# Router logits from column quarters, with moved work in the scan, output and last stages

### What is the reference?

```python
# scan, chunks of 32, per head and direction
cum = jnp.cumsum(gc, axis=2)
o = (jnp.einsum('bhts,bhsv->bhtv', scores, vc)
     + jnp.einsum('bhtk,bhkv->bhtv', qc * jnp.exp(cum), S))
S = (jnp.exp(last[:, :, 0, :])[..., None] * S
     + jnp.einsum('bhsk,bhsv->bhkv', kc * jnp.exp(last - cum), vc))
...
o = (o_f + o_b).transpose(0, 2, 1, 3)
o = rms_norm(o, norm_g).reshape(B, L, HGRN_WIDTH) * jax.nn.silu(og)
merged = jax.nn.sigmoid(ga) * (y_a @ w_branch_a) + jax.nn.sigmoid(gb) * (y_b @ w_branch_b)
x = x + gate1 * (merged @ w_out)
h2 = rms_norm(x, norm2) * (1 + scale2) + shift2
logits = hf @ w_router + b_router          # 1024 -> 32, float32
top_v, top_i = lax.top_k(logits, TOP_K)    # 4 of 32, softmax over them
x = x + gate2 * moe_ffn(h2, ...)
y = rms_norm(x, final_norm)
```

### What was edited?

In the scan `exponents` goes from VectorE to GpSimd, where it stands between the qx and qh products, with the scan instruction replaced by a few adds, and the kh product goes from GpSimd to VectorE. In the output stage the sum of the two directions goes from GpSimd to VectorE. In the merge the 32 router columns of each of eight k-slices stand in one of four column quarters of the array and the transposed tokens stream; a copy by ScalarE and one product with a 0/1 matrix (`fold`) add the quarters up. In the last stage the residual tiles 0 to 15 and the constant rows are loaded at the end of the expert stage, into buffers that the experts have done with, and there are four buffers.

```diff
+                def exponents(j, u):
+                    s = j * 2 + u
+                    for r in range(2):
+                        pool.wait_ge(cum_ready[r], s + 2)
+                    add = lambda out, a, b, op=ALU.add: nc.gpsimd.tensor_tensor(out, a, b, op)
+                    rh = lambda t: t.rearrange("p r h c -> p (r h) c")
+                    X, e, to = cross(sx), rh(ends[:]), rh(four(sx, IN))
+                    last = [at(ex[r], LAST[r], r) for r in range(2)]
+                    for r in range(2):
+                        add(ends[:, r], mids[:, r], last[r])
+                        add(X[:, r, :, 0:7:3], mids[:, r, :, 1:CPT], last[r][:, :, 0:3])
+                    pool.drain()
+                    nc.gpsimd.tensor_copy(to[:, :, 0:1], e[:, :, 0:1])
+                    add(to[:, :, 1:2], e[:, :, 0:1], e[:, :, 1:2])
+                    add(to[:, :, 3:4], e[:, :, 2:3], e[:, :, 3:4])
+                    add(rh(X[:, :, :, 4:5]), rh(X[:, :, :, 3:4]), rh(X[:, :, :, 6:7]))
+                    pool.drain()
+                    add(to[:, :, 2:3], to[:, :, 1:2], e[:, :, 2:3])
+                    add(to[:, :, 3:4], to[:, :, 1:2], to[:, :, 3:4])
+                    add(rh(X[:, :, :, 1:3]), rh(X[:, :, :, 3:5]), rh(X[:, :, :, 0:1]).to_broadcast([P, 2 * HEADS, 2]))
+                    pool.drain()
+                    for r in range(2):
+                        add(four(sx, QS)[:, r], four(sx, IN)[:, r], last[r], ALU.subtract)
+                    pool.drain()
+                    add(rh(four(sx, KE)), to[:, :, CPT - 1:CPT].to_broadcast([P, 2 * HEADS, CPT]), rh(four(sx, QS)),
+                        ALU.subtract).then_inc(sx_ready, 1)
...
                     for r in range(2):
                         pool.wait_ge(qk_ready[r], s + 3)
-                        pool.wait_ge(tr_ready[r], s + 1)
-                        scaled(chunks(kh[r]), chunks(kt[r]), factor(four(fac[:, u], KE), r, 0, CPT), CPT).then_inc(kh_ready[r], 1)
-                    for r in range(2):
...
                             ins = scaled(qx[r][:, :, slot:slot + n], later(c), factor(cross(fac[:, u]), r, 3 * c - 3, n), n)
                             slot += n
                         ins.then_inc(qx_ready[r], 1)
+                    if nxt:
+                        exponents(*nxt)
                     for r in range(2):
                         pool.wait_ge(o_ready[r], s + 1)
                         scaled(chunks(qh[r]), chunks(qt[r]), factor(four(fac[:, u], QS), r, 0, CPT), CPT).then_inc(qh_ready[r], 1)
...
                     s = j * 2 + u
+                    if not isinstance(s, int) or s:
+                        dve.wait_ge(sx_ready, s)
...
-                def exponents(j, u):
-                    s = j * 2 + u
-                    if not isinstance(s, int) or s:
-                        dve.wait_ge(fac_ready, s)
-                    for r in range(2):
-                        nc.vector.tensor_copy(lm[:, r], at(ex[r], LAST[r], r))
-                    dve.drain()
-                    nc.vector.tensor_tensor(ends[:], mids[:], lm[:], ALU.add)
-                    X = cross(sx)
-                    for r in range(2):
-                        nc.vector.tensor_tensor(X[:, r, :, 0:7:3], mids[:, r, :, 1:CPT], lm[:, r, :, 0:3], ALU.add)
-                    dve.drain()
-                    nc.vector.tensor_tensor_scan(sx[:, IN:IN + 32], head0[:], ends[:].rearrange("p r h c -> p (r h c)"), 0.0, ALU.mult, ALU.add)
-                    dve.drain()
-                    nc.vector.tensor_tensor(sx[:, QS:QS + 32], sx[:, IN:IN + 32], lm[:].rearrange("p r h c -> p (r h c)"), ALU.subtract)
-                    dve.drain()
-                    rh = lambda t: t.rearrange("p r h c -> p (r h) c")
-                    nc.vector.tensor_tensor(rh(four(sx, KE)), rh(four(sx, IN)[:, :, :, CPT - 1:CPT]).to_broadcast([P, 2 * HEADS, CPT]),
-                                            rh(four(sx, QS)), ALU.subtract)
-                    nc.vector.tensor_tensor(rh(X[:, :, :, 4:5]), rh(X[:, :, :, 3:4]), rh(X[:, :, :, 6:7]), ALU.add)
-                    dve.drain()
-                    nc.vector.tensor_tensor(rh(X[:, :, :, 1:3]), rh(X[:, :, :, 3:5]), rh(X[:, :, :, 0:1]).to_broadcast([P, 2 * HEADS, 2]),
-                                            ALU.add).then_inc(sx_ready, 1)
...
                 def queries_keys(j, u):
...
                         nc.vector.scalar_tensor_tensor(kt[r][:], e2[r][:], MOST, km[r][:], ALU.min, ALU.mult).then_inc(qk_ready[r], 1)
+                    dve.drain()
+                    dve.wait_ge(fac_ready, s + 1)
+                    for r in range(2):
+                        dve.wait_ge(tr_ready[r], s + 1)
+                        v = four(fac[:, u], KE)[:, r]
+                        v = v if r == 0 else v[:, :, ::-1]
+                        nc.vector.tensor_tensor(chunks(kh[r]), chunks(kt[r]), v.unsqueeze(3).to_broadcast([P, HEADS, CPT, CHUNK]),
+                                                ALU.mult).then_inc(kh_ready[r], 1)
...
                     s = j * 2 + u
                     if nxt:
                         sums(*nxt)
-                        exponents(*nxt)
                     state(s, u)
...
-                def total_of(t):
-                    nc.gpsimd.tensor_tensor(total[:, t], total[:, t], other[:, t], ALU.add).then_inc(sum_ready, 1)
...
-                        total_of(t + 3)
...
+                def total_of(t):
+                    nc.vector.tensor_tensor(total[:, t], total[:, t], other[:, t], ALU.add).then_inc(sum_ready, 1)
...
                 def scale(t):
...
                 for t in range(NT):
+                    if t + 3 < NT:
+                        total_of(t + 3)
...
+                def part_copy(t):
+                    act.wait_ge(part_ready, t + 1)
+                    nc.scalar.copy(part[:], pt[:, 0:P]).then_inc(part_sb, 1)
...
+                def partial(t):
+                    pe.wait_ge(hT_ready, t + 2)
+                    for i in range(KD // 4):
+                        for j in range(4):
+                            k = 4 * i + j
+                            mm = nc.tensor.matmul(pt[32 * j:32 * j + 32, 0:P], wr[:, k], hT[:, k], start=(i == 0), stop=(i == KD // 4 - 1))
+                    mm.then_inc(part_ready, 1)
                 def logits(t):
-                    pe.wait_ge(hT_ready, t + 2)
-                    for k in range(KD):
-                        mm = nc.tensor.matmul(pt[:, 0:E], hT[:, k], wr[:, k], start=(k == 0), stop=(k == KD - 1))
-                    mm.then_inc(lg_ready, 1)
...
+                    pe.wait_ge(part_sb, t + 1)
+                    nc.tensor.matmul(pt[:, 512:512 + E], part[:], fold[:], start=True, stop=True).then_inc(lg_ready, 1)
+                def branches(n, m, b, between=None):
...
                     pe.wait_ge(br_used, n * 4 + m + 1)
                     for half in range(2):
+                        if half and between:
+                            between()
                         cols = bass.ts(2 * m + half, P)
...
                     branches(n, 0, b)
                     if i is not None:
-                        logits(t - 2)
-                    branches(n, 1, b)
+                        partial(t - 2)
+                    branches(n, 1, b, (lambda: logits(t - 2)) if i is not None else None)
                     if i is not None:
...
                     for c in range(2):
                         if c and i is not None:
-                            logits(t - 1)
+                            partial(t - 1)
                         pe.wait_ge(po_used, t + c + 1)
                         for k in range(KD):
+                            if k == 2 and c and i is not None:
+                                logits(t - 1)
                             if k % 2 == 0:
                                 pe.wait_ge(ml_ready, n * 4 + k // 2 + 2)
...
+                for v in range(2):
+                    sp.dma_start(keep["g2"][:, v], mrows[v, 3].partition_broadcast(P)).then_inc(held_in, 16)
+                sp.dma_start(keep["fn"][:], io["final_norm"].partition_broadcast(P)).then_inc(held_in, 16)
+                for i in range(HELD // 2):
+                    sp.wait_ge(wl_ready, E * CHUNKS + min(i, RING - 1) + 1)
+                    sp.dma_start(x1_pair(keep, i), io["x1"][bass.ts(i, 2 * P), :].rearrange("(c p) d -> p c d", p=P)).then_inc(held_in, 16)
+                sp.wait_ge(held_in, 16 * (3 + HELD // 2))
...
+HELD = 16
+def x1_pair(keep, i):
+    if i < RING:
+        return keep["raw"][:, i].rearrange("p (c d) -> p c d", c=2)
+    t = keep["w1a_h" if i < RING + 2 else "w1a_l"][:, 0].rearrange("p k h n -> p (k h n)").bitcast(F32)
+    return t[:, i % 2 * 2 * D:i % 2 * 2 * D + 2 * D].rearrange("p (c d) -> p c d", c=2)
...
+                    sp.dma_start(r[:, t % BUF], io["ffn"][t * P:(t + 1) * P, :]).then_inc(r_in[t % BUF], 16)
+                for t in range(BUF):
                     load(t)
```

(92 more changed lines are left out.)

### Where does the old version spend its time?

One profiled execution on the slowest core, in us unless ns is written; L12 is line 12 of the kernel. 1 busy time (PEld: TensorE's weight loads), 2 busy tenths in 40 slices (PEclk: granted clock), 3 DMA queues, 4 the chain that ended last, 5 costly groups with the idle time before them and its releaser, 6 DMA issues. The chain is left out here.

```text
span 4801.9 us, 98648 instructions
## 1 busy us (share of the span) xinstructions
PE 4380.0 (91%) x38679; PEld 2817.3 (59%) x38680; DVE 2460.7 (51%) x3095; ACT 1948.5 (41%) x2342; POOL 1062.5 (22%) x1085
## 2 busy tenths in 40 slices
PE   6999999995765999699999999999999999999992
PEld 3444555544754667465666666666666666666661
DVE  5461000006986556656554546664676646446545
ACT  6121222214653111545443545554556545335442
POOL 1000000004662000022222222232223222222223
PEclk7999999997877999799999999999999999999996
DMA  7212222213345443456553546774677646346537
GB/s 290 72 59 72 82 80 75 80 48 105 100 119 186 139 137 114 179 174 223 176 169 105 184 152 232 249 246 145 201 261 250 224 153 217 115 142 195 193 108 256
DMA packets 246124, 756.99 MB, mean 158 GB/s; under 512 B 21376, under 2 KB 111040, under 8 KB 192800
## 3 DMA queue, kind: packets, MB, share of 16 engines
q1 hardware_dynamic: 194944, 595.27, 34.8%
q0 software_dynamic: 48512, 151.28, 12.5%
q10 hardware_dynamic: 2592, 9.44, 0.5%
HBM read 623.50 MB, written 132.42 MB: 157 GB/s over the span
## 5 line engine op out<-in xcount | busy, mean ns | idle before, releaser
L2065 PE MATMUL e_po<-e_w2h,e_aT 128*64 128x512 f16 x5088 | 797.2, 380 | 11.4 <-ACT e_aT L1934 11.2
L2065 PE MATMUL e_pg<-e_w1b_h,e_xT 128*64 128x512 f16 x5088 | 797.8, 380 | 6.8 <-DVE e_w1b_l L1995 6.6
L2065 PE MATMUL e_pg<-e_w1a_h,e_xT 128*64 128x512 f16 x5088 | 796.7, 380 | 4.0 <-ACT e_xT L1938 2.5
L1894 POOL DMA_INDIRECT ffn<-e_out,e_dcur x159 | 330.4, 2078 | 1143.0 <-ACT e_out L1945 846.1
L597 PE MATMUL p_acc<-hT_hi,p_wh 128*128 128x512 f16 (+1 forms) x1440 | 516.1, 358 | 9.6 <-DVE p_wl L488 9.6
L2065 PE MATMUL e_pg<-e_w1b_l,e_xT 128*64 128x512 f16 x2544 | 521.7, 380 | 0.0
L2065 PE MATMUL e_po<-e_w2l,e_aT 128*64 128x512 f16 x2544 | 521.5, 380 | 0.0
L2065 PE MATMUL e_pg<-e_w1a_l,e_xT 128*64 128x512 f16 x2544 | 521.3, 380 | 0.0
L598 PE MATMUL p_acc<-hT_lo,p_wh 128*128 128x512 f16 (+1 forms) x1440 | 516.0, 358 | 0.0
L599 PE MATMUL p_acc<-hT_hi,p_wl 128*128 128x512 f16 (+1 forms) x1440 | 516.0, 358 | 0.0
L2065 PEld LDWEIGHTS e_po<-e_w2h,e_aT 128*64 128x64 f16 x5088 | 356.6, 110 | 206.2 <-issue 15.1
(11 more groups left out here) (311 smaller groups left out, 7170.4 us busy)
## 6 DMA issues: line engine op xcount, KB each, us to landing
e_raw<-w_gate_up SPq DMA_DIRECT2D x256, 1024.0 KB, 7.2
e_raw<-w_down SPq DMA_DIRECT2D x128, 1024.0 KB, 7.0
proj<-p_ob POOLq DMA_DIRECT2D x32, 1152.0 KB, 4.6
m_w<-w_ada SPq DMA_DIRECT2D x12, 2048.0 KB, 12.2
p_raw<-w_in SPq DMA_DIRECT2D x36, 512.0 KB, 3.6
o_all<-proj SPq DMA_DIRECT2D x9, 2048.0 KB
e_bias<-b_gate_up SPq DMA_DIRECT2D x64, 256.0 KB
n_x<-x SPq DMA_DIRECT2D x18, 512.0 KB, 12.5
```

Of the source, the lines that this page charges most:

```text
L1894: pool.indirect_dma_start(ffn_rows, bass.IndirectOffsetOnAxis(ap=dcur[:], axis=0), out[:], None, compute_op=ALU.add).then_inc(out_done, 16)
L2065: mm = nc.tensor.matmul(to[HALF[h]], stationary(q), w(h), start=on, stop=off)
```

### What were the times without the change?

| what | before |
|---|---|
| median of 3 runs | 4807.55 us (4796.95 to 4809.34) |
| profiled execution | 4803.5 us, span 4801.9 us |
| PE busy | 4380.0 us (91%) |
| DVE busy | 2460.7 us (51%) |
| ACT busy | 1948.5 us (41%) |
| POOL busy | 1062.5 us (22%) |

### Did it help?

The edit saved 0.66% of the run time.

The kernel after takes 4768.03 us (median of 7 runs, 4760.39 to 4782.29), the one before 4799.61 us (7 runs, 4792.26 to 4809.34): 0.9934 of it, 95% interval 0.9919 to 0.995. The profiled execution took 4775.56 us, its span is 4773.8 us.

The account below looks back on a forecast made before the run. Stages run one after another: VectorE bounds scan (then a ring with GpSimd), output and last stage after its start; TensorE bounds merge. Gains 12 + 4 + 20 + 7 = 43 us give 4764 us, range 4738 to 4795.

Parts of the forecast that it names:

- scan 12: Scan stage: exponents to GpSimd and kh to VectorE save 0.7 us a step over 18 steps, 12 us.
- output 4: Output stage, VectorE-bound: sum costs 0.69 us, product falls from 1.75; 0.3 us gained for 18 tiles, some loss: 4 us.
- merge 20: Merge, TensorE's work counts: logits' 1.97 us becomes about 0.5 plus fold 0.25; 1.2 us saved for 18 tiles, about 20 us.
- last stage 7: Last stage: first product no longer waits for row constants until 4726.8 us; 7 us fall away, then 4 us a tile.
- The ring: Scan: qt waits for qh behind GpSimd's exponents; kh, sums, exponents, qh, qt and kt together take 14.8 to 15.8 us.
- The forecast gain of 0.7 us a step: Scan: expected saving per step, over 18 steps 12 us, from a step of 15.4 us before.
- The feared case: Scan: contention stretches small exponent operations to near 1 us, ring 19 us or more, kernel about 4840 us; chance of slower 0.04.
- the copy on ScalarE has room: Merge: ScalarE can take the copy of the quarter sums; only a little lost on it within the 20 us.

### Why the time lay in the range while one of four terms had the wrong sign

**The main cause.** The kernel became 31.6 us faster (4799.61 to 4768.03 us, 0.9934, interval 0.9919 to 0.995) because the scan stage became shorter: with the new scan stage alone in the kernel before, the time was 0.9937 of it (0.9915 to 0.9958), and with everything but the new scan it was 1.0001 (0.999 to 1.0013). By the time of the kernel without the new scan, the other three changes cancel within 6 us; in the two traces they are output stage -5.7 us, last stage -7.9, merge with the router logits +10.7. The traces put the scan's gain at 19 to 25 us (277.5 to 281.7 us in six traces with the new scan, 300.7 and 302.7 in two with the old), the medians at 27 or more; where the rest comes from was not found.

The prediction, 4764 us with a range of 4738 to 4795, holds the measured 4768.03 us. Its sum of 43 us was put together as scan 12, output 4, merge 20, last stage 7. By the traces these are 22.6, 5.7, -10.7 and 7.9: two terms were near, one was half the size of what was measured, and one had the wrong sign. That the sum came near is luck in good part, as its two large errors had opposite signs. The gain was put 11 us too high, 43 against 31.6; the time came closer, since the median before is 4799.61 us over 7 runs where the prediction had started from 4807.55 over 3. In the traces the 30.7 us too much for the merge were made up in part: 10.6 us more from the scan, 2.6 from the output and last stages, and 6.4 in the experts' stage, whose code is the same but for the loads at its end (in eight traces it took 2745 to 2757 us, and with wholly unchanged code beside the new scan 2746.6; what makes it vary was not found), less 3.8 us ahead of the scan: 28.1 us between the two spans.

**The scan: near in mechanism, too small in size.** The prediction had VectorE bound the stage, moved its 4.8 us of small operations a step, and foretold that qt would then wait for qh on GpSimd. That wait is there, 0.86 us a step. The ring, the loop of work in which each waits for the one before (kh, sums, exponents, qh, then qt and kt), was sized at 14.8 to 15.8 us and measured 14.09. The forecast gain of 0.7 us a step did not follow even from that: beside the 15.4 us of before, such a ring gives between 0.4 us lost and 0.6 gained. Its terms, forecast against measured: the two kh products 2.5 to 3.5, 1.68 us; the sums 4.7, 3.95; the exponents on GpSimd 4.3, 3.2, for they ran at 0.2 us each; qh counted twice at 2.0, once at 1.04, as only the first one stands ahead of a qt; qt and kt 1.3, 3.85, as all four of them are in the ring. The sums were the shorter because the two scans in them fell from 3.62 to 2.38 us. The feared case, small operations of near 1 us on GpSimd, did not come: where they stand in the order VectorE runs the update of the state and the masked copy, and beside these they take 0.2 us each.

It is still not the one wait that sets the step. With qh put ahead of the exponents that wait was gone and the step still was 14.09 us in the mean: one of GpSimd's small operations then stood beside VectorE's four products and took 2.37 us instead of 0.25, VectorE waited 0.51 us for the exponents, and its scans took 3.25 us instead of 2.38. The two engines hold each other up at several places of the step, and turning the order only moved where. The Trainium skill, page SBUF - State Buffer, section Who interferes with whom, states that a VectorE instruction with two SBUF inputs contends with a GpSimd instruction that reads SBUF, and calls the ports that they share "an exclusive lock". The traces agree for VectorE's product of q, 1.41 us beside GpSimd's qh and 0.67 with qh out of its way.

**The output stage: right.** The sum of the two directions costs VectorE 0.68 us a tile and the scaled product fell from 1.75 to 0.69 us once GpSimd no longer worked beside it; 5.7 us where 4 was forecast.

**The merge: the saving was sized too high and the waits were left out.** The prediction took TensorE's work for the time of the stage, as TensorE was busy in 436 of its 468 us. The step that failed is "the copy on ScalarE has room". It has time, 60 us of work in 306, but not the place in the order: it stands behind two casts that wait for VectorE, so TensorE waits 2.2 us in each step for a copy of 0.26 us. One more wait came with it. The old logits, 1.9 us of them, had hidden VectorE's 1.23 us read of the accumulator; the quarters take 0.64 us and leave 0.9 us bare.

Steps at the full clock show what this costs. A step of two tiles of the merge code of before took 48.5 us, 1.7 of it waits (in the kernel with the new scan alone). A step of the new merge code took 49.56 us, 4.1 of it waits (24.5 / 6, in the kernel without the new scan). So the work fell by 1.4 us, where 2.4 had been forecast, the waits grew by 2.4, and the step grew by 1.0.

The rest is the clock. In the kernel after, the granted clock fell to its lower level for some microseconds behind the waits in five of the six steps: 0.97 in the mean and a step of 50.96 us. The code of before does this too, in two of its six steps (0.99, 49.14 us a step); one such step took 50.0 us and its neighbour at 1.00 took 48.5. The new code did it in two traces (merge stage 477.2 and 480.1 us) and not in a third, with the same waits (468.5 us). So against the 466.5 us of before, in which the clock fell twice, the stage lost 2 us where the clock stayed up and 11 to 14 where it fell in nearly every step. The page TensorE: Matmul & The Clock Gate of the Trainium skill, section A second HAM failure mode: psum-queue depth-cycling, describes a kernel in which TensorE "micro-idles between MM groups" and the clock swings between its two levels. The stretch at 0.66 behind a wait of 2.2 us agrees with that; the other execution, at 1.00 behind the same wait, shows that such a wait does not always bring the clock down.

The repair shows the part of the copy. With only the copy moved ahead of the casts, that wait was gone, the clock was 1.00, and the merge stage took 462.9 us, 5.6 us less than the 468.5 of the late copy at the full clock (the kernel 4759.55 us, 0.9901 of before, interval 0.9877 to 0.9925). That is 3.6 us less than before and not 20: TensorE then waited 1.5 us a step for VectorE to read the logits. With that read put ahead of a 1.23 us subtraction too, the wait fell to 0.5 us and the stage to 453.9 us, 12.6 us less than before. A step then took 47.77 us, against 48.5 of the old code at the full clock. So the column quarters do pay in the traces, once the orders of ScalarE and VectorE are mended; until then all that was taken from TensorE's work came back as waits on them. Both repaired traces ran at 1.00, which does not show that the repair holds the clock up, since one trace without it did too.

**The last stage: right.** The first product starts 3.3 us behind the first load instead of 11.0, as the rows of constants are there already; the stage is 7.9 us shorter, 7 forecast. After that a tile takes 3.8 us, as before.

**What stays open.** How far each of the two moves in the scan, the exponents and kh, would go alone was not tried, and neither the output stage nor the last one was put back alone; their gains are read from traces. Why the clock stays up in one execution of the merge and falls in another was not found, nor why the kernel without the new scan took 4804 us in the median although its one trace has the output stage and the last one 13 us shorter than before and the merge only 2 us longer.

### What carries over to other kernels?

Work taken from a busy engine pays only if nothing was hidden behind it: before counting a saving on an engine that is busy in 436 of 468 us, list what its next instruction waits for and when that is ready. A copy between two products of the same engine needs a place in the copying engine's order ahead of instructions that wait for others, not only free time there. When several stages change at once, measure the stages and not only the sum, and put one back at a time; here a loss in one stage lay inside a gain of 32 us. And read a stage from more than one execution: the same merge code took 468.5, 477.2 and 480.1 us.

### What did the runs show of the hardware?

- A GpSimd tensor operation of 32 elements a partition was held for 2.37 us, until all four of VectorE's back-to-back 512-element products (1274.92 to 1277.39 us) had ended, and not for one of them; in the step before, an 8-element one was held for 2.58 us in the same way. At other places such operations take 0.25 and 0.22 us.
- GpSimd's small additions of 8 to 32 elements a partition take 0.2 us each, and thirteen of them and a copy, with four drains between, 3.2 us.
- The same merge code with the same waits, 2.2 us a step the longest, ran at a granted clock of 1.00 in one trace and of 0.97 in two. The merge code of before, whose longest wait is 1.3 us, ran at 0.99 in six steps, with the clock down once in each of two steps; a step with it down took 50.0 us and one without it 48.5.
- Sixteen passes of 128 columns in the four column quarters take 0.64 us, sixteen passes of 32 columns over the whole array 1.87 to 1.97 us.
